# HGRN pair products under level 64 as 64x64 blocks in the column halves of the array, two token tiles a bank, seven blocks of filling a level

## What was changed

The products of level -1 and of the levels under 64 are formed for the two 64-token halves of a tile only, each as a 128-row, 64-column product with its own half of the array and of the bank's partitions; the level 64 has one such product for each tile and head. Two token tiles share a bank. `hg_att` keeps the blocks inside the halves in one part and the late-by-early block in another; its masks are 64 wide. The multiplication with `hg_v` becomes two products inside the halves and one across them, the first for all tiles ahead of the second. `advance(fill, 6)` becomes `advance(fill, 7)`.

```diff
-                    hg_att = sb(o2, "hg_att", [P, NT, 4, P])
+                    hg_att = sb(o2, "hg_att", [P, 2, NT, 4, HALF])
...
+                    kk_, qq_ = (hg_k, hg_q) if lev < 0 else (hg_K, hg_Q)
-                    for t in range(NT):
-                        b = take(("hga", L, lev, t), ("hg_att", L, lev, t), core_banks)
-                        for h in range(4):
-                            ...
-                            ins = nc.tensor.matmul(b[:, h * P:(h + 1) * P], kk_[:, h, tok], qq_[:, h, tok], start=True, stop=True)
-                        ins.then_inc(*step("hga_done", L, lev, t))
+                    for two in range(2):
+                        b = take(("hga", L, lev, two), ("hg_att", L, lev, two), core_banks)
+                        for t in (2 * two, 2 * two + 1):
+                            for h in range(4):
+                                c = 256 * (t % 2) + HALF * h
+                                for cp in range(2):
+                                    early = slice(t * P + HALF * cp, t * P + HALF * cp + HALF)
+                                    if lev < len(HG_LEVELS) - 1:
+                                        ins = nc.tensor.matmul(b[unit(cp), c:c + HALF], kk_[:, h, early], qq_[:, h, early],
+                                                               start=True, stop=True)
+                                    elif cp == 0:
+                                        late = slice(t * P + HALF, t * P + P)
+                                        ins = nc.tensor.matmul(b[unit(0), c:c + HALF], kk_[:, h, early], qq_[:, h, late],
+                                                               start=True, stop=True)
+                        ins.then_inc(*step("hga_done", L, lev, two))
                     if lev < 6:
-                        advance(fill, 6)
+                        advance(fill, 7)
...
+                def attend(t, blocks):
+                    for h in range(4):
+                        cols = slice(h * P, (h + 1) * P)
+                        for late, early in blocks:
+                            ins = nc.tensor.matmul(ps[banks_of[("hgo", L, t)]][unit(late), cols],
+                                                   hg_att[unit(early), late - early, t, h, :], hg_v[unit(early), t, cols],
+                                                   start=h == 0 and late == early, stop=False, skip_group_check=True)
+                    return ins
+
+                for t in range(NT):
+                    take(("hgo", L, t), ("hg_o", L, t), core_banks)
+                    pe.wait_ge(*after("hg_att", L, len(HG_LEVELS) - 1, t // 2))
+                    attend(t, ((0, 0), (1, 1))).then_inc(*step("hgo_diag", L, t))
                 for t in range(NT):
-                    b = take(("hgo", L, t), ("hg_o", L, t), core_banks)
-                    pe.wait_ge(*after("hg_att", L, len(HG_LEVELS) - 1, t))
+                    pe.wait_ge(*after("hgo_diag", L, t))
+                    ins = attend(t, ((1, 0),))
                     if t:
                         pe.wait_ge(*after("hg_state", L, t - 1, 3))
-                    for h in range(4):
-                        ins = nc.tensor.matmul(b[:, h * P:(h + 1) * P], hg_att[:, t, h, :], hg_v[:, t, h * P:(h + 1) * P],
-                                               start=True, stop=t == 0)
-                        if t:
-                            ins = nc.tensor.matmul(b[:, h * P:(h + 1) * P], hg_Q[:, h, t * P:(t + 1) * P],
-                                                   hg_S[:, t, h, :], start=False, stop=True)
+                        for h in range(4):
+                            ins = nc.tensor.matmul(ps[banks_of[("hgo", L, t)]][:, h * P:(h + 1) * P], hg_Q[:, h, t * P:(t + 1) * P],
+                                                   hg_S[:, t, h, :], start=False, stop=h == 3, skip_group_check=True)
                     ins.then_inc(*step("hgo_done", L, t))
...
-                chain(v.memset(hg_att[:, :, :, :], 0.0))
+                chain(v.memset(hg_att[:, 0, :, :, :], 0.0))
                 def keep_pairs(lev):
-                    for t in range(NT):
-                        now("hga_done", L, lev, t)
+                    for two in range(2):
+                        now("hga_done", L, lev, two)
...
+                        if lev == len(HG_LEVELS) - 1:
+                            v.tensor_copy(hg_att[0:HALF, 1, 2 * two:2 * two + 2, :, :].rearrange("p t h n -> p (t h n)"),
+                                          b[0:HALF, :]).then_inc(*step("hg_att", L, lev, two))
+                            continue
+                        kept = hg_att[:, 0, 2 * two:2 * two + 2, :, :].rearrange("p t h n -> p (t h) n")
...
+                            v.copy_predicated(of_units(kept, hgt, 1), mask.bitcast(I32).unsqueeze(1).to_broadcast(
+                                [P, 8, HALF // (2 * hgt), hgt]), of_units(bank_units(b), hgt, 1)).then_inc(
+                                *step("hg_att", L, lev, two))
```

More of the change, by code:

```diff
@@ L59 @@
 HG_LEVELS = [1, 2, 4, 8, 16, 32, 64]
-N_CONST = K_HG + len(HG_LEVELS)
+N_CONST = K_HG + (len(HG_LEVELS) - 1) // 2
 R_LNG, R_LNB, R_MU, R_W0, R_A0, R_KK, R_KA, R_RK, R_LB, R_HN = 0, 32, 64, 79, 83, 87, 91, 95, 99, 107
@@ L87, in constants @@
     blocks += [pair(r, n, h) for h in RX_LEVELS[1:]] + [r == n]
-    blocks += [pair(j, i, h) for h in HG_LEVELS]
+    blocks += [pair(n, r, h) for h in HG_LEVELS[:-1]]
     return np.concatenate([np.asarray(b, np.float32) for b in blocks], axis=1)
@@ L299, in mask64, with pair_mask @@
             return cons[:, K_R64:K_R64 + 4, :].rearrange("p a n -> p (a n)")[:, HEAD * i:HEAD * i + HEAD]
+        def pair_mask(lev):
+            return cons[:, K_HG:K_HG + 3, :].rearrange("p a n -> p (a n)")[:, HALF * lev:HALF * lev + HALF]
         def all_units(m_):
@@ L984, in _ @@
                         pe.wait_ge(*after("hg_K", L, lev))
-                    for t in range(NT):
-                        b = take(("hga", L, lev, t), ("hg_att", L, lev, t), core_banks)
-                        for h in range(4):
-                            tok = slice(t * P, (t + 1) * P)
-                            kk_, qq_ = (hg_k, hg_q) if lev < 0 else (hg_K, hg_Q)
-                            ins = nc.tensor.matmul(b[:, h * P:(h + 1) * P], kk_[:, h, tok], qq_[:, h, tok], start=True, stop=True)
-                        ins.then_inc(*step("hga_done", L, lev, t))
+                    kk_, qq_ = (hg_k, hg_q) if lev < 0 else (hg_K, hg_Q)
[14 more added lines that the diff above has]
+                        ins.then_inc(*step("hga_done", L, lev, two))
                     if lev < 6:
-                        advance(fill, 6)
+                        advance(fill, 7)
                 run(fill)
@@ L1693, in _ @@
                 v.tensor_copy(hg_K[:, :, :], hg_k[:, :, :])
-                chain(v.memset(hg_att[:, :, :, :], 0.0))
+                chain(v.memset(hg_att[:, 0, :, :, :], 0.0))
                 def keep_pairs(lev):
-                    for t in range(NT):
-                        now("hga_done", L, lev, t)
+                    for two in range(2):
+                        now("hga_done", L, lev, two)
                         if lev >= 0:
-                            now("hg_att", L, lev - 1, t)
-                        b = ps[banks_of.get(("hga", L, lev, t), 0)]
+                            now("hg_att", L, lev - 1, two)
+                        b = ps[banks_of.get(("hga", L, lev, two), 0)]
+                        if lev == len(HG_LEVELS) - 1:
[3 more added lines that the diff above has]
+                        kept = hg_att[:, 0, 2 * two:2 * two + 2, :, :].rearrange("p t h n -> p (t h) n")
@@ L1702, in keep_pairs @@
                         if lev < 0:
-                            v.copy_predicated(hg_att[:, t, :, :], ident().bitcast(I32).unsqueeze(1).to_broadcast([P, 4, P]),
-                                              b[:, :].rearrange("p (h n) -> p h n", h=4)).then_inc(*step("hg_att", L, lev, t))
+                            v.copy_predicated(kept, mask64(R64_EYE).bitcast(I32).unsqueeze(1).to_broadcast([P, 8, HALF]),
+                                              b[:, :].rearrange("p (u n) -> p u n", n=HALF)).then_inc(*step("hg_att", L, lev, two))
@@ L1705, in keep_pairs @@
                         else:
                             hgt = HG_LEVELS[lev]
[L1707 to L1710, removed]
+                            mask = pair_mask(lev).rearrange("p (n two s) -> p n two s", two=2, s=hgt)[:, :, 1, :]
@@ L1727, in _ @@
                     if lev:
-                        now("hga_done", L, lev - 1, NT - 1)
+                        now("hga_done", L, lev - 1, 1)
                         v.tensor_tensor(view(hg_K)[:, :, 0, :], view(hg_k)[:, :, 0, :], e1, ALU.mult)
@@ L1737, in _ @@
                 now("hg_expP", L)
-                now("hga_done", L, len(HG_LEVELS) - 1, NT - 1)
+                now("hga_done", L, len(HG_LEVELS) - 1, 1)
```

## The program it belongs to

```python
def hgrn2_mix(q_raw, f_raw, i_val, out_gate, lb, norm_g):
    q = jax.nn.sigmoid(q_raw.astype(f32))
    log_f = jnp.logaddexp(jnp.log(lb), jnp.log1p(-lb) + jax.nn.log_sigmoid(f_raw.astype(f32)))
    k = -jnp.expm1(log_f)
    ...
    G = jnp.cumsum(g, axis=3)
    diff = jnp.where(causal, G[..., :, None, :] - G[..., None, :, :], -jnp.inf)
    att = jnp.sum(q[..., :, None, :] * jnp.exp(diff) * k[..., None, :, :], axis=-1)
    intra = jnp.einsum('bnhts,bnhsv->bnhtv', att, v)
    ...                                        # states of the chunks: S
    inter = jnp.einsum('bnhtk,bnhkv->bnhtv', q * jnp.exp(G), S_in)
    o = (inter + intra)
    ...
```

## The kernel as it stood

| what | before |
|---|---|
| median of 3 runs | 3191.64 us (3190.53 to 3192.31) |
| the profiled execution | 3191.01 us, its span 3189.2 us |
| TensorE (PE) busy | 3035.5 us, 95% |
| VectorE (DVE) busy | 1401.0 us, 44% |
| ScalarE (ACT) busy | 566.3 us, 18% |
| GpSimd (POOL) busy | 2316.1 us, 73% |
| mean granted TensorE clock | 0.98 |

### Its profile

The page is one execution under the profiler, slowest core; times in us unless marked ns, Lnnn a source line. Parts: engine busy times, 40 slices in busy tenths (PEclk is TensorE's granted clock), DMA queues, the critical chain, the costliest instruction groups (busy, mean ns, idle before and its releaser), DMA issues. The chain is left out here.

```text
span 3189.2 us, 46255 instructions
## 1 busy us (share of the span) xinstructions
PE 3035.5 (95%) x19506; PEld 2497.7 (78%) x19506; DVE 1401.0 (44%) x1811; ACT 566.3 (18%) x915; POOL 2316.1 (73%) x1877
## 2 busy tenths in 40 slices
PE   8999999889999999999899999998899999999996
PEld 7888777777778878888688887777777788788875
DVE  4221323766746562211752215148666465622136
ACT  1000025443310010000110001353433100100000
POOL 8988786533249979888889987765331599899875
PEclk9999999999999999999899999999999999999998
DMA  4333332111013333332323323311210233333231
GB/s 140 100 99 100 93 119 61 43 50 39 29 41 98 120 99 102 97 99 93 95 90 99 99 95 110 99 55 35 55 40 22 60 93 125 99 99 99 93 106 66
DMA packets 202027, 267.83 MB, mean 84 GB/s; under 512 B 12352, under 2 KB 130460, under 8 KB 201692
## 3 DMA queue, kind: packets, MB, share of 16 engines
q1 hardware_dynamic: 195200, 244.82, 25.1%
q10 hardware_dynamic: 6620, 20.04, 1.8%
HBM read 258.52 MB, written 6.29 MB: 83 GB/s over the span
## 5 line engine op out<-in xcount | busy, mean ns | idle before, releaser
L1082 POOL TENSOR_TENSOR w_hi<-w_raw,zero 128x512 fp32r<-128x512 f32 (+2 forms) x936 | 1058.8, 1131 | 764.7 <-PE ps L838 754.6
L1085 POOL TENSOR_TENSOR w_lo<-w_raw,w_hi 128x512 fp32r<-128x512 f32 (+2 forms) x936 | 1283.3, 1371 | 73.5
L838 PE MATMUL ps<-hT_hi,w_hi 128*128 128x512 f32 x2288 | 916.0, 400 | 18.7 <-DVE hT_lo L1538 12.6
L838 PE MATMUL ps<-hT_hi,w_lo 128*128 128x512 f32 x2288 | 895.6, 391 | 0.0
L838 PE MATMUL ps<-hT_lo,w_hi 128*128 128x512 f32 x2288 | 895.6, 391 | 0.0
L838 PEld LDWEIGHTS ps<-hT_hi,w_hi 128*128 128x128 f32 x2288 | 431.0, 188 | 119.0 <-POOL w_lo L1085 15.6
L838 PEld LDWEIGHTS ps<-hT_hi,w_lo 128*128 128x128 f32 x2288 | 430.9, 188 | 92.9
L838 PEld LDWEIGHTS ps<-hT_lo,w_hi 128*128 128x128 f32 x2288 | 431.6, 189 | 88.2 <-issue 2.9
L1581 DVE TENSOR_TENSOR act_raw<-silu,ps 128x512 f32<-128x512 f32 x88 | 59.9, 681 | 641.2 <-PE ps L838 641.2
L838 PE MATMUL ps<-w_hi,aT_hi 128*128 128x512 f32 x704 | 274.3, 390 | 0.0
L838 PE MATMUL ps<-w_lo,aT_hi 128*128 128x512 f32 x704 | 274.0, 389 | 0.0
(11 more groups left out here) (297 smaller groups left out, 3588.0 us busy)
## 6 DMA issues: line engine op xcount, KB each, us to landing
w_raw<-in_w_in SPq DMA_DIRECT2D x104, 512.0 KB, 3.6
w_raw<-in_ffn_wg SPq DMA_DIRECT2D x176, 256.0 KB, 2.8
w_raw<-in_ffn_wu SPq DMA_DIRECT2D x176, 256.0 KB, 3.1
w_raw<-in_ffn_wd SPq DMA_DIRECT2D x88, 512.0 KB, 3.6
w_raw<-in_w_in SPq DMA_DIRECT2D x96, 128.0 KB, 2.3
w_raw<-in_w_out SPq DMA_DIRECT2D x16, 512.0 KB, 3.7
w_raw<-in_ple_gate SPq DMA_DIRECT2D x16, 512.0 KB, 3.7
ln_rows<-in_ln_g ACTq DMA_DIRECT2D x8, 512.0 KB, 3.9
```

The source lines that it names most:

```text
L838: ins = nc.tensor.matmul(o, l_, r_, start=first, stop=last)
L1082: nc.gpsimd.tensor_tensor(w_split[0][:, q, kk, 0:w], w_raw[:, r, kk, 0:w], zero[:, 0:1].to_broadcast([P, w]), ALU.add).then_inc(*step("w_h ...
L1085: nc.gpsimd.tensor_tensor(w_split[1][:, q, kk, 0:w], w_raw[:, r, kk, 0:w], w_split[0][:, q, kk, 0:w].bitcast(F32), ALU.subtract).then_inc( ...
```

## On the chip

The kernel needs nearly the same time, 0.21% less.

| what | before | changed |
|---|---|---|
| median | 3191.94 us (17 runs) | 3185.52 us (17 runs, 3184.12 to 3187.81) |
| ratio to before | | 0.9979, 95% interval 0.9971 to 0.9986 |
| span of the profiled execution | 3189.2 us | 3183.0 us |
| TensorE busy | 3035.5 us | 3022.9 us |
| VectorE busy | 1401.0 us | 1392.9 us |

The kernel is 6.4 us faster, where 13 us were forecast. The time lies inside the range, but the gain is half of what the sum gave. In the changed kernel the level products are L998 (L1002 for the level 64), the masked copies L1736 and L1731, the write that releases the RWKV weights L1769, the first products with these L333, the chunk states L1029, the multiplication with `hg_v` L1038 with the states L1053, and the dense filling L842.

What follows compares the result with a forecast made beforehand. It took VectorE's chain up to the hg_Q write that releases the small RWKV weights as the bound. 12 - 4 - 1.5 gave 6.5 us a layer, 13 us for both: 3178.5 us, range 3169 to 3188 us.

Steps and rivals of the forecast that it cites:

- 12 us off the chain: VectorE's chain through the levels, up to the hg_Q write releasing the RWKV weights: 13 us fall away, less 1 us, per layer.
- half speed behind the wait, about 1.5 us: TensorE stands longer before the RWKV weights, filling used up earlier; work behind may run at half speed, about 1.5 us a layer.
- products overlap in the two halves, 35 ns a record: Level products on TensorE: at 35 ns a record, a level of 64 records takes about 2.2 us instead of 3.74 us.
- The rival that rested on the opposite, 3215 us: Level products: halves don't overlap, 110 ns a record, 7 us a level, TensorE leads; about 3215 us; slower given 0.04.
- 4 us more in the multiplication with hg_v: TensorE's path, per layer: 64 diagonal records at 61 ns plus 32 cross records at some 110 ns, against 32 at 117 ns.
- The forecast's picture of the levels: In the levels TensorE waits 6.25 us for VectorE once a layer; VectorE waits for products elsewhere, 2.6 us in one group.

## Review

### Why the forecast was right in kind and twice too large

**The main cause of the measured outcome.** The chain of VectorE and TensorE through the HGRN levels, from the first products to the first products with the small RWKV weights, became 10 us shorter in each layer (85.9 to 76.0 us). Behind it 6.9 us a layer were lost. 4.0 us of that lie in the multiplication of the attention with `hg_v`, which the change splits into 64x64 blocks (10.4 us instead of 6.4 us). The other 2.9 us lie in products that ran at 1.2 instead of 2.4 GHz after TensorE had stood idle for 5.75 us before the RWKV weights. Two layers of 3.1 us are 6.2 us, the difference of the two profiled spans.

The idle stretch came from the seventh block of filling a level: it used up the 48 blocks before the last level, and TensorE had too little left for the 8.4 us between VectorE's last write and the RWKV products. With six blocks, all else as changed, the kernel took 3178.5 us instead of 3185.5 us. So the block products alone are worth 13 to 14 us, and the seventh block took 7 us of it back. Letting the first RWKV products wait for their own two loads only, with seven blocks, brought 3172.0 us. Both shortened the idle stretch to 1.3 to 2.7 us, kept the clock at its upper level and shortened the work behind by 2.9 us a layer.

**The step "12 us off the chain" failed in its size: it was 9.9 us.** It was summed from half the level copies (6 us; measured 5.3 us, from 12.3 to 7.0 us), half the diagonal copies and the memset (2 us; measured 1.2 + 0.9 us), VectorE's two waits for products (5.2 us; measured 4.0 us), less 1 us for levels in which TensorE would be the later one. These parts hold: 1.2 us of the waits stayed, which is about the 1 us taken off. What the step put at nothing is that VectorE's other instructions don't keep their length. With seven blocks of filling at a faster pace GpSimd spends 49 us of the window instead of 36 us on the 384-wide weights. Beside that work the `hg_p` update rose from 1590 to 1697 ns, the LoRA mixing from 6.0 to 7.1 us, and all of VectorE's arithmetic on this chain from 51.4 to 54.0 us, 2.6 us. That the waits for products had been real is shown by issuing the products twice: 8.4 us of waits a layer came back, and 7.3 us of time in all.

**The step "half speed behind the wait, about 1.5 us" failed in its size too: it was 2.9 us**, and it is the one with a cure. The first RWKV products alone lost 0.95 us (1.13 to 2.08 us). The first chunk-state products (1.16 to 2.07 us) and the filling behind them ran at the lower clock too. The forecast did say that the filling would be used up earlier and that the products start 8.4 us after the release, whatever comes before. It took both as given and didn't ask what six blocks would cost or save. The two steps together are 3.5 us a layer, 7 us for both layers, and that is what the forecast was too large by.

**The step "products overlap in the two halves, 35 ns a record" was right.** A level of 64 records took 2.08 us at full clock, 33 ns a record, against 117 ns for the 128-column ones (32 in 3.74 us). The Trainium skill, "TensorE: Matmul & The Clock Gate", Part 3: Packing small matmuls, says that small products placed in different tiles of the array run at the same time. This trace agrees: the level 64, whose 32 records have no partner, took 2.08 us as well, 65 ns a record. The rival that rested on the opposite, 3215 us, did not occur. Its price was also off: without any overlap 64 records at 65 ns are 4.2 us by estimate and not 7 us, and its 3.3 us in each of seven levels had been added for one layer only.

**The step "4 us more in the multiplication with hg_v" was right** at 4.0 us by the profile (3.9 + 3.5 - 3.7 had been summed). Its parts came near too. The diagonal records took 55 ns instead of 61 ns. The cross records had been put at 110 ns without a row for it; they start 109 ns apart, and with the changes between 64-row and 128-row products a tile's eight took 128 ns each. With the multiplication put back to 128x128 products the stretch behind the levels was 4.1 to 4.5 us shorter, though the time fell by 5 us and not by 8 us; in the first layer of that profile the loads landed later, which is 1.5 us of it.

**The forecast's picture of the levels was not complete.** It says that TensorE waits for VectorE once a layer. In the kernel before there are two long waits, 3.59 us before the first level and 6.25 us before the level 32, and the products behind both ran at the lower clock (6.53 and 5.68 us instead of 3.74 us). The change left both waits nearly as they were (3.00 and 6.92 us), so this did not move the sum.

**What stays open.** The clock fell behind 3.0 us of idle time before the first level in both layers of the changed kernel (its products took 3.41 and 3.57 us). With doubled copies it fell behind the same idle time in the second layer (3.59 us) and not in the first (2.08 us). What decides was not tried. That VectorE's instructions are longer beside GpSimd's work is read from rows of the same instruction with and without it; no run took GpSimd's work away. Of the 8 us that the split multiplication costs by the profile, some 2 us were not seen in the time of the run without it and are not explained.

### What to carry to other kernels

When a chain gets shorter, follow it to the first load that is issued at its end. The time from that issue to the work that needs the load doesn't shrink (8.4 us before and after), so the work kept for it mustn't shrink either; where it is used up earlier, idle time grows there, and the clock behind it can be halved. Here one block a level fewer was worth 7 us, and waiting only for the loads that are read 13.5 us. A change of layout and a change of how much filling stands between are two changes: tried apart, the first brought 13 to 14 us and the second cost 7 us. Splitting a product into blocks paid in the levels, where half the result was never needed and the blocks have partners. In the multiplication with `hg_v` the whole was needed: the diagonal blocks in pairs cost as much as the whole had cost, and the cross blocks, alone on the array, made it dearer by 4 us a layer.

### What the runs showed of the hardware

- 128-row, 64-column float32 products in the two column halves: 64 records in 2.08 us, 33 ns each; 32 of them without a partner also took 2.08 us, 65 ns each.
- 64x64 blocks times 128 columns: records start 109 ns apart, two at a time where they have a partner in the other quadrant and one at a time where they have none. A tile's eight without a partner, between 128-row products, took 1.02 us.
- TensorE's low clock followed idle stretches of 5.8 and 6.9 us each time in the changed kernel. Behind one of 3.0 us the same 64 records took 3.41 us in one place and 2.08 us in another.
- Six loads issued within 3.3 us landed 5.3 to 6.4 us after the issue of the last; the two that were needed first landed 2.4 to 3.6 us after their issue.
- A 128x1024 float32 VectorE update took 1.22 to 1.23 us with GpSimd quiet and 1.74 to 1.93 us within GpSimd's work.
